# Three more first-block projections in seven products, with two weight sums made by accumulating transfers

**Profile.** How to read it: one execution, slowest core, us unless ns; L and a number is a source line. 1 busy time by engine, 2 the same in 40 slices (tenths; PEclk the granted TensorE clock), 3 DMA queues, 4 the chain that set the end, 5 groups by cost and what they waited for, 6 DMA issues and landing times.

```text
span 1582.2 us, 20568 instructions
## 1 busy us (share of the span) xinstructions
PE 1262.6 (80%) x9054; PEld 797.0 (50%) x9054; DVE 552.8 (35%) x943; ACT 201.4 (13%) x413; POOL 0.5 (0%) x5
## 2 busy tenths in 40 slices
PE   9999999999756846756656665675676999999998
PEld 8967988854313412212212221221221488999985
DVE  5788666732000100101001010010010497798522
ACT  1102033020000000000000000000000211135411
POOL 0000000000000000000000000000000000000000
PEclk9999999999978968878878878877878999999999
DMA  9443165589999999999999999999999654434240
GB/s 365 156 164 130 65 220 226 208 356 426 438 431 436 427 436 437 433 429 441 431 432 436 431 439 432 432 439 431 432 437 425 286 213 159 161 113 167 108 160 27
DMA packets 20565, 507.00 MB, mean 320 GB/s; under 512 B 4240, under 2 KB 4368, under 8 KB 6544
## 3 DMA queue, kind: packets, MB, share of 16 engines
q1 hardware_dynamic: 20208, 505.70, 76.5%
q10 hardware_dynamic: 288, 0.26, 0.0%
HBM read 504.91 MB, written 1.05 MB: 320 GB/s over the span
## 4 chain that ended last, share of the span: by engine, by line
PE 54%; DMA 40%; DVE 5%; issue 1%; ACT 0%; SPq 0%; DVEq 0%; ACTq 0%
DMA ring<-in_experts 37%; PE psP L1317 12%; PE psP L1370 11%; PE psP L753 10%; PE psP L1368 6%; PE psP L801 4%; DMA arena<-in_experts 2%; PE psA L816 2%; DVE arena L1981 2%; PE psP L1477 1%; PE psB L1694 1%; DVE ring L1981 1%; PE psB L1303 1%; PE psA L732 1%; PE psP L1417 0%
## 5 line engine op out<-in xcount | busy, mean ns | idle before, releaser
L1981 DVE TENSOR_TENSOR X<-X,psA 128x512 f32<-128x512 f32 x66 | 45.3, 687 | 695.2 <-PE psA L816 681.0
L753 PE MATMUL psP<-arena 128*32 128x512 f32 x1024 | 150.4, 740 | 133.9 <-DMA arena<-in_experts 133.8
L753 PE MATMUL psP<-ring,arena 128*32 128x512 f32 x1024 | 150.7, 742 | 131.7 <-DMA ring<-in_experts 131.7
L753 PEld LDWEIGHTS psP<-ring,arena 128*32 128x32 f32 x1024 | 38.2, 132 | 239.6 <-issue 235.8
L753 PEld LDWEIGHTS psP<-arena 128*32 128x32 f32 x1024 | 35.9, 132 | 242.2 <-DMA arena<-in_experts 123.5
L1370 PE MATMUL psP<-arena,ring 128*128 128x128 f32 x944 | 111.4, 276 | 1.9 <-DVE ring L1981 1.9
L1370 PEld LDWEIGHTS psP<-arena,ring 128*128 128x128 f32 x944 | 108.1, 192 | 3.4 <-DVE ring L1981 2.5
L1317 PE MATMUL psP<-ring,arena 128*128 128x512 f32 (+2 forms) x240 | 85.9, 515 | 0.0
L801 PE MATMUL psP<-arena 128*32 128x512 f32 x512 | 66.5, 678 | 19.1 <-DMA arena<-in_experts 17.7
L801 PE MATMUL psP<-ring,arena 128*32 128x512 f32 x512 | 65.5, 663 | 19.3 <-DMA ring<-in_experts 17.9
L1981 DVE TENSOR_TENSOR arena<-arena 128x1024 f32<-128x1024 f32 (+6 forms) x103 | 79.2, 798 | 1.5
(11 more groups left out here) (349 smaller groups left out, 1381.4 us busy)
## 6 DMA issues: line engine op xcount, KB each, us to landing
arena<-in_experts SPq DMA_DIRECT2D x7, 4096.0 KB, 21.3
ring<-in_experts SPq DMA_DIRECT2D x7, 4096.0 KB, 22.9
ring<-in_u_gl SPq DMA_DIRECT2D x6, 2048.0 KB, 8.2
ring<-in_u_hq SPq DMA_DIRECT2D x2, 2048.0 KB, 23.4
ring<-in_u_hv SPq DMA_DIRECT2D x2, 2048.0 KB, 11.2
ring<-in_u_hg SPq DMA_DIRECT2D x2, 2048.0 KB, 8.8
ring<-in_u_ga SPq DMA_DIRECT2D x2, 2048.0 KB, 8.7
ring<-in_u_gb SPq DMA_DIRECT2D x2, 2048.0 KB, 8.7
```

The lines of the kernel that those rows point to most:

```text
L753: mm = pe.matmul(z[j * CAP:(j + 1) * CAP, :], x[:, 4 * half + k, j * CAP:(j + 1) * CAP], held[c % 4][:, k // 2, j, (k % 2) * 512:(k % 2 + ...
L1981: return dve.tensor_tensor(o, a, b, op)
```

**Old kernel.**

| | before |
|---|---|
| device time, median of 3 (lowest to highest) | 1583.83 us (1582.14 to 1585.29) |
| the profiled execution's own time; its span | 1583.95 us; 1582.2 us |
| TensorE, VectorE, ScalarE busy over the span | 80%, 35%, 13% |
| mean DMA rate | 320 GB/s |
| stretch 88 to 103 us (`cl`): TensorE, VectorE busy | 15.00 of 15, 11.20 of 15 us |
| stretch 124 to 139 us (`hg1`): TensorE, VectorE busy | 15.00 of 15, 10.67 of 15 us |
| stretch 139 to 155 us (`ga0`, `cnorm`): TensorE, VectorE busy | 15.55 of 16, 13.69 of 16 us |
| stretch 155 to 170 us (`ga1`): TensorE, VectorE busy | 15.00 of 15, 10.74 of 15 us |
| stretch 170 to 186 us (`gb0`): TensorE, VectorE busy | 15.78 of 16, 14.32 of 16 us |

**Reference program.**

```python
def first_block(x, ...):                       # x: 256 tokens x 1024, float32
    h = rmsnorm(x, attn_norm_w)
    z = h @ w_in                               # 1024 x 6848
    hq, hf, hi, hg, cq, ckv, kr, gate_a, gate_b = jnp.split(z, split_idx, axis=-1)
    o_a = hgrn2_mixer(hq, hf, hi, hg, ...)     # gated linear recurrence, 8 heads
    o_b = mla_mixer(cq, ckv, kr, ...)          # latent attention
    y = sigmoid(gate_a) * (o_a @ w_branch_hgrn) + sigmoid(gate_b) * (o_b @ w_branch_mla)
    x = x + y @ w_out
    h = rmsnorm(x, ffn_norm_w)
    return rmsnorm(x + hierarchical_moe(h, ...), final_norm_w)   # 64 experts, 8 groups

def reference(...):
    return second_block(first_block(x, ...), mem_2, ...)
```

**Change tried.**

`cl`, `hg1` and `ga1` are made in seven products as well. For `ga1` VectorE makes all sums; for `cl` and `hg1` a plain transfer brings one quarter of the weights into a scratch, and GpSimd issues two transfers that add another quarter, one into the scratch and one into the ring, so that VectorE is left with the second sum and the late one. The signs of the scheme are turned so that both of these sums are additions. The weights of a unit are laid out quarter by quarter in DRAM and in the ring. Each projection's sums stand in the plan in the step before its own, and scratches are dealt out anew.

```diff
--- before.py
+++ after.py
@@ -127,9 +127,9 @@
 
 
 SLOTS_2 = 3
-FIRST = ["hq0", "hq1", "hv0", "hv1", "hg0", "ga0", "gb0", "gb1", "wa0", "wa1", "wb0", "wb1"]
+FIRST = ["hq0", "hq1", "hv0", "hv1", "cl", "hg0", "hg1", "ga0", "ga1", "gb0", "gb1", "wa0", "wa1", "wb0", "wb1"]
 FAST = FIRST + ["dq", "dv", "dk", "mv", "mq", "dg", "mk", "mg", "xq", "xg", "gl0", "gl1", "gl2", "gl3", "gl4", "gl5"]
-BY_TOKENS = {"hv0", "hv1", "hg0", "dq", "dv", "dk", "mv", "mq", "mk"}
+BY_TOKENS = {"hv0", "hv1", "cl", "hg0", "hg1", "dq", "dv", "dk", "mv", "mq", "mk"}
 
 
 GATED = ("hq", "hg", "ga", "gb", "dg", "mg", "xg", "gl")
@@ -138,6 +138,10 @@
 
 HALVES = ["x", "oa", "ob", "mid"]
 HALVES_OF = {n: {"wa": "oa", "wb": "ob"}.get(n[:2], "x" if n in FIRST else "mid") for n in FAST}
+
+
+
+BY_DMA = ["cl", "hg1"]
 
 
 PRODUCTS = [(2, 0, 256), (1, 0, 0), (6, 0, 512), (5, 0, 768), (7, 1, 0), (3, 1, 256), (4, 1, 512)]
@@ -238,10 +242,11 @@
     late("hq1")
     proj("hq1")
     sums("hv1")
+    sums("cl")
     late("hv0")
     proj("hv0")
     p.append(("level", 0, "AB"))
-    before = {"cl": "hg0", "hg1": "ga0", "ga1": "gb0", "gb0": "gb1"}
+    before = {"cl": "hg0", "hg0": "hg1", "hg1": "ga0", "ga0": "ga1", "ga1": "gb0", "gb0": "gb1"}
     fill = ["hv1", "cl", "ch", "hg0", "hg1", "ga0", "ga1", "gb0"]
     for n in range(1, len(LEVELS) + 2):
         if fill[n - 1] == "ga0":
@@ -374,7 +379,7 @@
     n = 0
     for name, arg, _ in PLAN:
         if name == "sums":
-            n += 2 if arg[1] == 0 or arg[0] not in FIRST else 1
+            n += (0 if arg[0] in BY_DMA else 2) if arg[1] == 0 else 1 if arg[0] in FIRST else 2
             if arg[1]:
                 SUMMED[arg[0]] = n if arg[0] in FIRST else n - 1
                 SUMMED_LAST[arg[0]] = n
@@ -528,11 +533,11 @@
         ring_free = ring[:, SLOTS_2, :]
         in_fours = lambda ap: ap.rearrange("p (k n) -> p k n", k=4)
         w_spare = [in_fours(spare[:, 2048 + 1024 * i:3072 + 1024 * i]) for i in range(2)]
-        w_10, w_7, w_8 = ([area(a, 4, 256, off=1024 * i) for i in range(2)] for a in (10, 7, 8))
+        w_9, w_10, w_7, w_8 = ([area(a, 4, 256, off=1024 * i) for i in range(2)] for a in (9, 10, 7, 8))
 
         w_apart = [area(8, 4, 256, off=1024), C[:, :, 0:512].rearrange("p t (k n) -> p t k n", k=2)]
-        first_sums = {"hq0": w_spare, "hq1": w_10, "hv0": w_spare, "hv1": w_10, "hg0": w_spare, "ga0": w_10,
-                      "gb0": w_spare, "gb1": w_apart,
+        first_sums = {"hq0": w_spare, "hq1": w_10, "hv0": w_spare, "hv1": w_10, "cl": w_9, "hg0": w_spare, "hg1": w_9,
+                      "ga0": w_10, "ga1": w_spare, "gb0": w_apart, "gb1": w_spare,
                       "wa0": w_7, "wa1": w_8, "wb0": w_7, "wb1": w_8}
         w_sums = [[x.rearrange("p (k n) -> p k n", k=4) for x in t] for t in
                   ((spare[:, 2560:3584], area(9, 1024), area(11, 1024, off=1024)),
@@ -600,6 +605,7 @@
         o_summed, index_added = sem("o_summed"), sem("index_added")
         weighed, mid_squares, mid_roots = sem("weighed"), sem("mid_squares"), sem("mid_roots")
         mid_ready = sem("mid_ready")
+        t1_in, t1_made, t3_made = ([sem(f"{n}_{i}") for i in range(2)] for n in ("t1_in", "t1_made", "t3_made"))
         halved, summed, made, kept, merged, spent = (
             sem(n) for n in ("halved", "summed", "made", "kept", "merged", "spent"))
 
@@ -653,13 +659,23 @@
             slot, _, _, (_, _, _, cols, kc) = unit_at[name]
             return ring[:, slot, 0:kc * cols].rearrange("p (k n) -> p k n", k=kc)
 
+        def quarter_of(name, kh, nh):
+
+            at = 1024 * (2 * kh + nh)
+            return ring[:, unit_at[name][0], at:at + 1024].rearrange("p (k n) -> p k n", k=4)
+
+        def quarter_in(name, kh, nh):
+
+            at = 1024 * (2 * kh + nh)
+            return ins[f"u_{name}"][:, at:at + 1024].rearrange("p (k n) -> p k n", k=4)
+
         def wait_unit(e, name):
             e.wait_ge(unit_at[name][1], unit_at[name][2])
 
         def sums_of(name):
 
             if name in FIRST:
-                return (*first_sums[name], unit_ap(name)[:, 4:KC, 0:256])
+                return (*first_sums[name], quarter_of(name, 1, 0))
             return w_sums[(FAST.index(name) - len(FIRST) + 1) % 2]
 
         def by_k(t, k):
@@ -679,7 +695,7 @@
             if arg[:2] in ("hv", "hg"):
                 i = int(arg[2])
                 return (hv if arg[1] == "v" else GH)[:, :, 512 * i:512 * i + 512]
-            return {"dv": dv, "mv": mv}.get(arg, rope_in)
+            return {"dv": dv, "mv": mv, "cl": C}.get(arg, rope_in)
 
         def feats_of(arg):
 
@@ -1185,6 +1201,15 @@
                     sp.dma_start(memT.rearrange("p k s -> p (k s)"), ins["memT"]).then_inc(memT_in, 16)
                     sp.dma_start(wxvb, ins["u_xvb"].rearrange("p (k n) -> p k n", k=KC)).then_inc(xvb_in, 16)
                     sp.dma_start(wrow, ins["final_norm_w"].unsqueeze(0).broadcast_to([P, D])).then_inc(row_in, 16)
+                if UNITS_1[n - 1][0] == "cl":
+
+                    wait_full(sp, ("proj", "hf0"))
+                    wait_empty(sp, ("root_row", "x"))
+                    sp.dma_start(sums_of("cl")[0], quarter_in("cl", 0, 0)).then_inc(t1_in[0], 16)
+                if UNITS_1[n][0] == "ga0":
+
+                    wait_full(sp, ("proj", "cl"))
+                    sp.dma_start(sums_of("hg1")[0], quarter_in("hg1", 0, 0)).then_inc(t1_in[1], 16)
                 load(UNITS_1, n)
                 if UNITS_1[n][0] == "wa1":
                     sp.dma_start(rtw[:, :, 0:8], ins["router_group_w"][0].rearrange("(k p) n -> p k n", p=P)).then_inc(rt_in, 16)
@@ -1289,6 +1314,12 @@
         @block.gpsimd
         def _(pool):
 
+            for q, arg in enumerate(BY_DMA):
+                pool.wait_ge(t1_in[q], 16)
+                pool.dma_start(sums_of(arg)[0], quarter_in(arg, 0, 1), accum_op=ALU.add).then_inc(t1_made[q], 16)
+                wait_unit(pool, arg)
+                pool.dma_start(quarter_of(arg, 0, 1), quarter_in(arg, 1, 1), accum_op=ALU.add).then_inc(t3_made[q], 16)
+
             pool.wait_ge(rounds_ready, 1)
             wait_full(pool, ("proj", "xva"))
             pool.memset(selTs, 0.0).then_inc(no_rows, 1)
@@ -1340,13 +1371,12 @@
             def seven(key, arg):
 
                 q, regions = FAST.index(arg), list(USE[key])
-                w, of = unit_ap(arg), HALVES_OF[arg]
+                (b11, b12), (b21, b22) = ([quarter_of(arg, kh, nh) for nh in range(2)] for kh in range(2))
+                of = HALVES_OF[arg]
                 h, s = {"oa": oaT, "ob": obT}.get(of, hT), h_sums[of]
                 t1, t2, t4 = sums_of(arg)
-                low, high = slice(0, 256), slice(256, 512)
-                factors = {1: (h[:, 0:4, 0:P], w[:, 0:4, low]), 2: (h[:, 4:KC, 0:P], w[:, 4:KC, low]),
-                           3: (s[:, 3], w[:, 4:KC, high]), 4: (h[:, 4:KC, P:S], t4),
-                           5: (s[:, 0], t1), 6: (s[:, 1], t2), 7: (s[:, 2], w[:, 0:4, high])}
+                factors = {1: (h[:, 0:4, 0:P], b11), 2: (h[:, 4:KC, 0:P], b21), 3: (s[:, 3], b22),
+                           4: (h[:, 4:KC, P:S], t4), 5: (s[:, 0], t1), 6: (s[:, 1], t2), 7: (s[:, 2], b12)}
                 outs = 1 if arg in BY_TOKENS else 2
                 each = 4 * outs
                 stop_at = upto or len(PRODUCTS) * each
@@ -1362,6 +1392,9 @@
                             pe.wait_ge(summed, SUMMED[arg])
                         if n == 7:
                             may_fill(pe, key, regions[1])
+                            if arg in BY_DMA:
+                                q_dma = BY_DMA.index(arg)
+                                pe.wait_ge(t3_made[q_dma % 2], 16 * (q_dma // 2 + 1))
                         if n == 4:
                             pe.wait_ge(summed, SUMMED_LAST[arg])
                     if outs == 1:
@@ -2030,14 +2063,14 @@
 
                 return ap.rearrange("p h (n b) -> p (h n) b", b=2 * b)
 
-            last_used = {"hv0": "hq0", "hv1": "hq1", "hg0": "hv0", "ga0": "hv1", "gb0": "hg0", "wb0": "wa0", "wb1": "wa1"}
+            last_used = {"hv0": "hq0", "hv1": "hq1", "hg0": "hv0", "hg1": "cl", "ga0": "hv1", "ga1": "hg0", "gb1": "ga1", "wb0": "wa0", "wb1": "wa1"}
             last_used |= {n: FAST[FAST.index(n) - 2] for n in FAST[len(FIRST) + 2:]}
 
             def add_up(arg, part):
 
 
-                w, (t1, t2, t4) = unit_ap(arg), sums_of(arg)
-                low, high = slice(0, 256), slice(256, 512)
+                (b11, b12), (b21, b22) = ([quarter_of(arg, kh, nh) for nh in range(2)] for kh in range(2))
+                t1, t2, t4 = sums_of(arg)
                 if part == 0:
                     wait_unit(dve, arg)
                     if arg in last_used:
@@ -2046,25 +2079,30 @@
                         wait_full(dve, ("proj", "hf0"))
                     if arg in ("wa0", "wa1"):
                         wait_full(dve, ("hg_out", 0))
-                    if arg == "gb1":
+                    if arg == "gb0":
 
```

(33 more changed lines are left out.)

**Predicted.** VectorE was taken to set how much of TensorE's saved 5.3 us reaches the end. Terms of -0.3, +0.5, -0.6, +3.1 and -0.5 gave +2.2 to 2.6 us; the forecast was 1586.2 us, range 1583.0 to 1590.0.

**After the run.** Run time stayed within half a per cent, up by 0.35%.

| | before | after |
|---|---|---|
| median, all timed runs | 1582.65 us (1582.14 to 1585.29, 15 runs) | 1587.84 us (1586.54 to 1592.66, 15 runs) |
| ratio after to before | | 1.0035, 95% interval 1.0027 to 1.0042 |
| span of the profiled run | 1582.2 us | 1586.7 us |
| first copy of level 1 to first copy of level 7 | 81.91 us | 87.08 us |
| TensorE busy in it | 81.46 us | 79.27 us |

What follows compares the result with a forecast made beforehand.

Steps and rivals of the forecast that it cites:

- The likeliest case: Whole kernel: time within 0.2% of the kernel before, chance 0.52.
- the slower side: Whole kernel: slower by over 0.2%, chance 0.38; faster by over 0.2% was given 0.10.
- the sum of 2.2 us: Lower end of the predicted net loss of 2.2 to 2.6 us, from -0.3 + 0.5 - 0.6 + 3.1 - 0.5.
- VectorE, not TensorE, sets the stretch: From 73 to 187 us: VectorE decides what of the 5.3 us removed from TensorE reaches the end.
- cl gains 0.3, hg1 0.6, ga1 0.5 us: In these three steps, VectorE's idle 4.34, 4.6 and 4.75 us before the level is filled by the late sum and what follows.
- hg0 loses 0.5 us: Step of hg0: the sum for hg1 goes before a late sum with hardly any slack, loss about 0.5 us.
- ga0 loses 3.1 us: Step of ga0: three new sums between cnorm and late sum, 3 x 1.15 us less the present small wait.
- gb0 keeps its length, and the shift reaches the end whole: After ga1: gb0 and gb1 unchanged; the experts' stream starts when the first block's last projections free its buffers.
- The adding transfers are hidden: Transfers that add, on mostly idle queues: no cost; if late, VectorE stands before its second sum, 1590 us or more.
- The other side, 1580.5 us: In ga0, other slack overtakes the late sum, so TensorE's 5.3 us come through for two of three projections: 1580.5 us.
- the strongest rival: Explanation tried in the follow-ups: adding transfers cost the time by late landing and contention; no chance given.

**Why the prediction was right in its direction and range, and where its sum was too small.**

The prediction was 1586.2 us, 1583.0 to 1590.0; measured were 1587.84 us after and 1582.65 us before. It forecast a loss of 2.2 to 2.6 us, and 5.2 us were measured. The likeliest case it named was no change beyond 0.2%; it gave the slower side, which came, 0.38. That the range held is in part luck: of the 3.0 us by which the sum of 2.2 us fell short in the steps, 2.1 us arose in `ga0` and 1.0 us in `hg0`, mostly from a loss of clock and a stop of TensorE that the sum had no term for.

**The main cause.** The three weight sums that `ga1` needs in seven products were put on VectorE between the norm of the latent and the late sum of `ga0`, at a point where TensorE was already waiting for VectorE (0.45 us before). They lengthen this step by 3.52 us, and the wait of 3.98 us that they give to TensorE brings the granted clock down, so that the next product takes 3.68 us where it took 2.05: together 5.16 us, 20.87 us against 15.71. With `ga1` alone put back to a plain projection the step was 15.70 us and the kernel took 1583.43 us against 1583.39 us before, ratio 1.0003 (0.9994 to 1.0013).

**Point by point.**

- *VectorE, not TensorE, sets the stretch.* Right for the changed kernel in `cl`, `hg1`, `ga0` and `ga1`, where TensorE waits for VectorE's late sum; in `ch` and `hg0` the chain stays on TensorE. Before the change the chain ran over TensorE nearly throughout, and the saving there only uncovered VectorE. Between the first copies of level 1 and level 7 TensorE's busy time fell from 81.46 to 79.27 us although it holds a product at the low clock, VectorE's rose from 63.75 to 79.47 us, and the stretch grew from 81.91 to 87.08 us. The share of 35% that VectorE has of the whole span doesn't show this; in this stretch it was busy for 78% before the change and 91% after.
- *cl gains 0.3, hg1 0.6, ga1 0.5 us, by filling VectorE's idle time of over 4 us with the late sum and what follows it.* Right: 0.34, 0.66 and 0.43 us (steps of 15.11, 15.37 and 15.53 us became 14.77, 14.71 and 15.10). TensorE's savings of 1.7 to 1.8 us in each of them did not come through.
- *hg0 loses 0.5 us, for the sum of hg1 ahead of its late sum.* Too small: 1.51 us, and by another path. TensorE doesn't wait for the late sum in this step; what it has more than before is a stop of 1.36 us inside product 5. The sum of `hg1`, 0.44 us late because VectorE waited for a transfer that landed 12.0 us after its issue, is hidden behind this stop. TensorE began product 4 at 120.92; without the stop it would have reached it at 119.56, and the late sum ended at 120.26, so a loss of some 0.8 us would have been left (an estimate from these rows). With the adding transfers left out the stop was 0.53 us and the loss 0.79 us; with `ga1` plain and the transfers running, 0.68 and 0.84 us. The cause of that stop stays open.
- *ga0 loses 3.1 us.* This is the term that was too small: 5.16 us. The length of the sums was nearly right: 3.52 us, since the small wait was not to be subtracted; VectorE came to the late sum without a pause before and after the change, so every sum ahead of it counted in full. What was left out is that the wait of 3.98 us costs TensorE its clock. With 16 further matmuls put into that wait product 4 took 2.05 us, the step 19.23 us, and the kernel 1586.34 us, ratio 1.0020 (1.0010 to 1.0030): 1.64 us of the loss are the clock. Its price is not fixed: in two other kernels with this wait the step was 20.57 and 21.34 us.
- *gb0 keeps its length, and the shift reaches the end whole.* Right: the first copy of level 7 to the start of gb1's products is 15.82 us in both (170.74 to 186.56, 174.22 to 190.04), and 5.17 us of difference in the steps stand beside 5.2 us in the medians. Only the medians show it for the end of the kernel, since what follows level 7 varies by up to 2.8 us between the single profiles.
- *The adding transfers are hidden; if late, 1590 or more.* Right for `cl`; for `hg1` one was late by 0.44 us, which the stop in `hg0` hid. That they cost the time was the strongest rival, and it fell twice: with `cl` and `hg1` plain and no such transfer at all the kernel was as slow, ratio 1.0032 (1.0020 to 1.0043), and with only the transfers left out as well, 1.0035 (1.0020 to 1.0049).
- *The other side, 1580.5 us, if slack took in the sums of ga1.* There was no such slack at that place: the rows after cnorm run without a gap into the late sum. VectorE did stand idle for 1.57 us just before these rows, waiting for TensorE's share of the norm, but its program order puts the sums behind them.

The sum of what the steps show: ga0 +5.16, hg0 +1.51, cl -0.34, ch -0.07, hg1 -0.66, ga1 -0.43, together +5.17 us.

The late sum is a `tensor_tensor` of 128x1024 in float32 at 1.22 us. The Trainium skill (VectorE: DVE Perf Modes, the section on the TRN2 errata) gives (N+151)/0.96 ns for such an addition, which makes an estimate of 1224 ns at N = 1024; the trace agrees.

**What to carry to other kernels.**

Work saved on TensorE brings little in a step whose chain then runs through VectorE: here 1.84 us saved in each of two projections shortened their own steps by only 0.35 and 0.67 us, and the step between them gave that back, so that the kernel didn't change (ratio 1.0003). Before adding work to an engine, look at the place in its program order and ask who waits behind it, and not at its mean share; ahead of a row that TensorE already waited for, three added sums counted with their full 3.5 us. The price is higher still if the wait that they make lets TensorE lose its clock, as 3.98 us did here, and 0.96 and 1.36 us did not. To split such a loss, fill the wait with matmuls into unused columns: what then comes back is the clock, and what remains is the work. Whether `ga1` in seven pays with its sums at another place, before the norm or behind the late sum, was not tried.
